# First loads in halves, rounded history numerators, and earlier convolution steps in a streaming encoder layer

## The chip, the cores and the metric

The kernel runs on the 8 cores of one Trainium2 chip, the same program on each core with other data. The metric is the device time of the slowest core in microseconds (us). A core has TensorE (matmul, "PE" in the profile, its weight loads "PEld"), VectorE ("DVE"), ScalarE ("ACT"), GpSimd ("POOL") and SyncE ("SP"), which here issues every DMA on one queue. The engines run their own instruction lists in order and meet at semaphores.

## The reference

One layer of a hybrid encoder is computed for a prompt of 1024 tokens and for 8 sample streams of 16 tokens, with width 1024. Core c owns 128 prompt tokens and one sample stream.

```
xn = RMSNorm(x);  q, k, v, o, i, f, glu, xq, gates = split(xn @ w_in)
A: mLSTM, 4 heads x 256:  num = w_inter * (q . C) + sum_s s_js v_s
   den = w_inter * (q . n) + sum_s s_js;  h = num / max(|den|, exp(-m))
B: u = ga * sigmoid(gb);  c = causal depthwise conv of u, width 31;  silu(LayerNorm(c))
C: attention of xq over 256 memory tokens, whose keys and values are RMSNorm(mem) @ w_mem_kv
x += RMSNorm(sum_b sigmoid(gate_b) * (branch_b @ w_branch_b) @ w_out)
x += RMSNorm(SwiGLU(RMSNorm(x)))
```

The history part of A is computed without keys and values of other cores' tokens: scores of the own queries against the raw rows x of the 7 history tiles (`hist_scores`), the weighted sum of those rows, U (`hist_rows`), and then per head the numerator U W_v (`hist_values`).

## The kernel before, in words

Weights come as units of 128 x 1024 float32 (512 KB), in the order of their use, into a ring of 11 places (`RAW`); SP loads unit u when unit u - 11 was used (`load_w`, L431 to L440). TensorE works through the units in order. Units 0 to 7 give the memory keys, 8 to 15 the memory values, 16 to 31 (GLU0 to GLU0 + 15) the GLU columns, then follow q, k, the turned keys, the raw rows of x, values (V0 on), the query of the cross-attention, output gates, branches, output projection and feed-forward.

Several stages split a float32 operand into a rounded high part (type F32R, copied by ScalarE) and a low part (subtracted by VectorE), and run three F32R matmuls in place of one float32 matmul: high x high, high x low, low x high. Before the change this is done for memory units 3 to 15 (`weight_high`, `weight_low`), for the history scores and for the history rows, and not for the history numerators, which are float32 matmuls of `U_X` against the value weights (L730).

**Start.** SP loads the first memory tokens (x chunks 0 and 1), then weight unit 0, then 1, and so on. VectorE scales chunk 0 into `A_mem` (L1361), ScalarE chunk 1 (L977); TensorE's unit 0 waits for w 0 and for the scaled tiles one by one. ScalarE squares each chunk of tokens (`squares`, L970), VectorE adds the squares up (`chunk_reduce`, L1326 to L1328), TensorE takes the mean in a small matmul (`chunk_mean`, L575), placed between two units by the table `NORM_AT`, and the rest of the norm follows (`chunk_var`, `chunk_diag`, `chunk_spread`, `chunk_scale`). A chunk j whose squares are due at unit n has its reduction and mean at unit n + 1. NORM_AT is 5, 7, 9, 12, 15, 18, 21, 24 and 27 for chunks 2 to 10. In each unit u of this stage VectorE's order is: low part of unit u + 4, norm steps and own scalings (`chunk_steps`), and then the scaling of the keys (`mem_scaled`, units 0 to 7, which frees the bank of the unit) or the GLU product (`glue`, odd units from 17 on).

**Convolution.** VectorE applies 31 taps to 8 channel blocks in 248 steps (`conv`, L1551; two chains run interleaved). The steps are dealt out by index: 36 ahead of the first q unit, then a few at a time between other work, the last ones among the value heads. The sample stream's 30 earlier rows (`state_conv`) are loaded into `ext` by SP late in the GLU stage (L483).

**History.** The first score tile waits until all 8 tiles of the low query part `q_lo` are written:

```
if t == 0:
    pe.wait_ge(q_low, KT)
```

`hist_rows(k)` gives one PSUM tile of U per k, alternating between two banks; ScalarE evicts it to `U_X` (L1107), and tile k waits for the eviction of k - 2. After that come the four heads in turn: own values (`head_values`, two PSUM banks, evicted by VectorE to `v_T`, L1625), numerators (`hist_values`), eviction by ScalarE (`keep_inter`). The value units V0 + 3 to V0 + 7 can be loaded only when the last tile of `hist_rows` has used the ring's places.

Of the kernel before, what the change touches and what calls it, by code (L numbers as in the profile page):

```python
# [165 lines left out]
def trunk(nc, a, o):  # L166
    ctx = ExitStack()
    with ctx:
# [57 lines left out]
        U_X = sb("U_X", [P, KT, H, P], F32, s_R)  # L226
# [26 lines left out]
        s_wa.close()  # L253
        q_lo = sb("q_lo", [P, KT, H, P], F32R)
# [44 lines left out]
        s_U.close()  # L299
        s_at = ExitStack()  # L300
# [12 lines left out]
        s_num.close()  # L313
        s_t = ExitStack()
# [31 lines left out]

        x_loaded = [sem(f"x_loaded{s}") for s in range(X_RING)]
        hist_loaded = [sem(f"hist_loaded{t}") for t in range(HT)]
        w_gained = sem("w_gained")
        w_high, w_lowered, m_high, m_lowered, mv_done = (sem(n) for n in ("w_high", "w_lowered", "m_high", "m_lowered", "mv_done"))  # L350
# [46 lines left out]
        def low_half(u):  # L397

            return lo_b[:, u - KT] if KT <= u < KT + 4 else w_low[:, raw_slot(u)]

# [28 lines left out]
        def _(sp):  # L429
# [24 lines left out]
            load_x(0)  # L454
            load_x(1)
            load_w(0)
# [15 lines left out]
            for u in range(RAW, NU):  # L472
# [48 lines left out]
        def _(pe):  # L521
# [17 lines left out]
            def mem_keys(u):  # L539

                wait_loaded(pe, u)
# [4 lines left out]
                for k in range(KT):  # L546
                    if u == 0:
                        pe.wait_ge(mem_scl[0], k + 1)
# [111 lines left out]
            def hist_scores(t):  # L660

                if t == 0:
                    pe.wait_ge(q_low, KT)
# [4 lines left out]
                for k in range(KT):  # L668
                    for i, (x, q) in enumerate(((x_hi, q_hi), (x_hi, q_lo), (x_lo, q_hi))):
# [4 lines left out]
            def hist_rows(k):  # L674

                if k >= 2:
                    pe.wait_ge(u_read, k - 1)
# [26 lines left out]
            def head_tile(h, k):  # L704

                return raw(V0 + 2 * h + k // 4).rearrange("p k c -> p (k c)").rearrange("p (k c) -> p k c", k=4)[:, k % 4]
# [251 lines left out]
        def _(act):  # L958
# [16 lines left out]
            act.wait_ge(x_loaded[1], 16)  # L975
            for k in range(KT):
                nc.scalar.activation(A_mem[:, k, P:2 * P], x_in[:, 1, k], ACT.Copy, scale=cols[:, V_MEM, k:k + 1]).then_inc(mem_scl[1], 1)  # L977
            squares(0)
# [22 lines left out]
            weight_high(SPLIT)  # L1001
            weight_high(SPLIT + 1)
# [98 lines left out]

            for k in range(KT):
# [4 lines left out]
                nc.scalar.activation(U_X[:, k].rearrange("p h c -> p (h c)"), PS[:, 2 + k % 2, :], ACT.Copy, scale=cols[:, V_MIX, k:k + 1]).then_inc(u_read, 1)  # L1107
# [32 lines left out]

            keep_inter(0)
            keep_inter(1)
            decay_exp()
# [171 lines left out]
        def _(dve):  # L1315
# [43 lines left out]
            dve.wait_ge(x_loaded[0], 16)  # L1359
            for k in range(KT):  # L1360
                nc.vector.tensor_scalar(A_mem[:, k, 0:P], x_in[:, 0, k], cols[:, V_MEM, k:k + 1], None, ALU.mult).then_inc(mem_scl[0], 1)  # L1361
# [18 lines left out]
            chunk_diag(1)  # L1380
            dve.wait_ge(n_bc, 2)
# [85 lines left out]
            def chunk_steps(u):  # L1467
# [4 lines left out]
                for j in chunk_at(u, 3):  # L1472
                    if j < 4:
                        chunk_diag(j)
                for j in chunk_at(u, 4):
# [506 lines left out]
```

## Time and profile before

| | |
|---|---|
| median of 3 runs | 618.13 us (618.05 to 639.54) |
| profiled execution | 617.36 us, span of its slowest core 615.6 us |
| cores in the profiled execution | 614.6 to 615.6 us, granted TensorE clock 0.996 to 0.998 |
| TensorE busy | 594.5 us, 97% |
| VectorE busy | 283.1 us, 46% |
| ScalarE busy | 140.3 us, 23% |
| DMA | 124.17 MB, mean 202 GB/s |

The span is the time from the first to the last instruction of the core; the run's own time is a little longer. The clock is a share of full speed. A busy TensorE is one with a matmul in flight, so that it may still be slowed by something else. The other engines are idle for more than half of the span, and their share says little: what matters is whether in some stage they finish later than TensorE needs them.

### The profile page before, as it was taken

To read this page: it belongs to the slowest core of one execution; us is meant where nothing else is said; L and a number is where in the kernel's file an instruction comes from. 1 tells how busy PE (TensorE), PEld (TensorE's weight loads), DVE (VectorE), ACT (ScalarE), POOL (GpSimd) and SP (SyncE) were. 2 spreads that over 40 slices of the span, in tenths; PEclk is the share of its full clock that TensorE was granted. 3 is DMA by queue.
4 is the path that set the end of the run, shared out by engine and by line. 5 is a ranking of instruction groups with operands and counts; after the bars stand their busy time and mean duration, and the time that the engine had idled before them with its cause. 6 is when DMAs were issued, how large, how long until landed. Compare 5 with 4: busy or idle time off the path is not lost.

```text
span 615.6 us, 10388 instructions; the slowest of 8 cores (614.6 to 615.6 us)
## 1 busy us (share of the span) xinstructions
PE 594.5 (97%) x4272; PEld 558.5 (91%) x4272; DVE 283.1 (46%) x748; ACT 140.3 (23%) x299; POOL 18.7 (3%) x44
## 2 busy tenths in 40 slices
PE   3999999999899999999999999999999999999995
PEld 3988999999888888899888899999999999999994
DVE  4577125599767989445753231211114622232003
ACT  5452221242333221101256310000022300001000
POOL 3000000000000000000000000000001000000000
PEclk9999999999999999999999999999999999999998
DMA  8985999178395000184884556688988778988821
GB/s 248 321 276 164 304 298 286 29 232 273 98 116 128 1 0 2 42 267 137 266 281 144 172 186 197 223 277 275 294 270 265 249 265 270 269 276 270 268 90 38
DMA packets 39183, 124.17 MB, mean 202 GB/s; under 512 B 9272, under 2 KB 9912, under 8 KB 38624
## 3 DMA queue, kind: packets, MB, share of 16 engines
q1 hardware_dynamic: 39136, 123.51, 65.9%
q8 instruction: 34, 0.56, 0.4%
q14 instruction: 13, 0.11, 0.1%
HBM read 121.21 MB, written 2.28 MB: 201 GB/s over the span
## 4 chain that ended last, share of the span: by engine, by line
PE 89%; DVE 4%; DMA 3%; ACT 2%; issue 1%; SPq 1%; DVEq 0%; ACTq 0%
PE PS L533 48%; PE PS L948 7%; PE PS L670 6%; PE PS L684 6%; PE PS L566 3%; PE PS L718 3%; PE PS L622 2%; PE PS L653 2%; PE PS L730 2%; DMA w_raw<-in_weights 2%; PE PS L701 2%; PE PS L855 1%; PE PS L879 1%; DMA x_in<-in_x_chunks 1%; SPq L440 1%
## 5 line engine op out<-in xcount | busy, mean ns | idle before, releaser
L533 PE MATMUL PS<-A_own,w_raw 128*128 128x144 f32 (+1 forms) x1152 | 156.0, 293 | 0.0
L533 PEld LDWEIGHTS PS<-A_own,w_raw 128*128 128x128 f32 x1152 | 150.4, 190 | 1.7 <-issue 1.5
L533 PE MATMUL PS<-f_op,w_raw 128*128 128x144 f32 x704 | 87.0, 286 | 0.0
L533 PEld LDWEIGHTS PS<-f_op,w_raw 128*128 128x128 f32 x704 | 86.5, 190 | 0.4 <-issue 0.2
L1551 DVE SCALAR_TENSOR_TENSOR c_out<-ext,taps,c_out 128x174 f32<-128x174 f32 x240 | 76.7, 390 | 0.0
L1750 DVE SCALAR_TENSOR_TENSOR ga<-g_th,PS 128x144 f32<-128x144 f32 x24 | 7.3, 305 | 81.1 <-PE PS L533 81.1
L948 PE MATMUL PS<-G_op,w_raw 128*128 128x144 f32 x352 | 43.3, 286 | 0.0
L948 PEld LDWEIGHTS PS<-G_op,w_raw 128*128 128x128 f32 x352 | 43.2, 190 | 0.0
L1769 DVE TENSOR_SCALAR y_o<-PS,cols 128x144 f32<-128x144 f32 x16 | 5.9, 368 | 50.8 <-ACT l_sq L1224 50.8
L1207 ACT ACTIVATE g_th<-PS 128x144 f32<-128x144 f32 x24 | 7.0, 290 | 92.1 <-PE PS L533 92.1
L670 PE MATMUL PS<-q_hi,x_hi 128*128 128x512 f32 x56 | 22.7, 406 | 1.6 <-DVE q_lo L1573 1.6
L1252 ACT ACTIVATE f_th<-ga 128x144 f32<-128x144 f32 x22 | 7.1, 323 | 70.4 <-DVE ga L1834 70.4
L551 PE MATMUL PS<-A_mem,w_raw 128*128 128x256 f32 x48 | 13.7, 454 | 9.2 <-DMA w_raw<-in_weights 9.2
L684 PE MATMUL PS<-P_hi,R_hi 128*128 128x512 f32 x56 | 22.4, 400 | 0.2 <-DVE w_low L1540 0.2
L1834 DVE TENSOR_TENSOR ga<-PS,rms 128x144 f32<-128x144 f32 x22 | 6.8, 307 | 33.8 <-PE PS L533 33.8
L684 PE MATMUL PS<-P_lo,R_hi 128*128 128x512 f32 x56 | 22.2, 396 | 0.0
L670 PE MATMUL PS<-q_hi,x_lo 128*128 128x512 f32 x56 | 22.1, 395 | 0.0
L670 PE MATMUL PS<-q_lo,x_hi 128*128 128x512 f32 x56 | 22.1, 394 | 0.0
L684 PE MATMUL PS<-P_hi,w_low 128*128 128x512 f32 x56 | 22.0, 394 | 0.0
L551 PEld LDWEIGHTS PS<-A_mem,w_raw 128*128 128x128 f32 x48 | 11.0, 233 | 11.2 <-issue 9.2
L533 PE MATMUL PS<-y_cv,w_raw 128*128 128x144 f32 x128 | 17.5, 290 | 0.0
L533 PE MATMUL PS<-k_T,w_raw 128*128 128x144 f32 x128 | 17.0, 286 | 0.0
(292 smaller groups left out, 874.0 us busy)
## 6 DMA issues: line engine op xcount, KB each, us to landing
w_raw<-in_weights SPq DMA_DIRECT2D x202, 512.0 KB, 5.3
w_raw<-in_x_rows SPq DMA_DIRECT2D x8, 512.0 KB, 5.4
A_hist<-in_x_chunks SPq DMA_DIRECT2D x7, 512.0 KB, 11.0
x_in<-in_x_chunks SPq DMA_DIRECT2D x3, 512.0 KB, 5.5
C_S<-in_state_c SPq DMA_DIRECT2D x1, 1028.0 KB, 9.5
out_state_s<-C_S SPq DMA_DIRECT2D x1, 1028.0 KB, 8.9
cache_kT<-in_cache_k SPq DMA_DIRECT2D x1, 1024.0 KB, 12.7
cache_v<-in_cache_v SPq DMA_DIRECT2D x1, 1024.0 KB, 10.5
```

What stands on the lines that cost most here:

```text
L533: last = nc.tensor.matmul(out_tile(out_no(u), width), raw(u)[:, k], moving(k), start=k == 0, stop=k == KT - 1)
L551: last = nc.tensor.matmul(PS[:, bank(u), 0:MEM], raw(u)[:, k], A_mem[:, k], start=k == 0, stop=k == KT - 1)
L566: last = nc.tensor.matmul(PS[:, bank(n), :], x[:, k, P * z:P * (z + 1)], w[:, :, k], start=k == 0 and i == 0, stop=k == KT - 1 and i == 2)
L622: last = nc.tensor.matmul(PS[0:n, slice_bank(t), cols_], x, (w_state_g if t < HT else w_state_in)[:, k, cols_], start=k == 0, stop=k == KT ...
L653: last = nc.tensor.matmul(PS[:, 4 + k % 4, P * h:P * (h + 1)], raw(WK0 + 2 * h + z)[:, k], q_T[:, 2 * h + z, 0:P], start=z == 0, stop=z == 1)
L670: last = nc.tensor.matmul(PS[:, t % 2, :], x[:, t % 2, k], q[:, k].rearrange("p h c -> p (h c)"), start=k == 0 and i == 0, stop=k == KT - ...
L684: last = nc.tensor.matmul(PS[:, 2 + k % 2, :], x, p[:, t].rearrange("p h c -> p (h c)"), start=t == 0 and i == 0, stop=t == HT - 1 and i == 2)
L701: last = nc.tensor.matmul(y_tile(k), raw(RO0 + r)[:, k], v_all[:, r - 1 if r else HT], start=r == 0 and k % 3 == 0, stop=r == HT and k in ...
L718: last = nc.tensor.matmul(out_tile(n, NOWN), head_tile(h, k)[:, P * c:P * (c + 1)], A_own[:, k, NH:NCOL], start=k == 0, stop=k == KT - 1)
L730: last = nc.tensor.matmul(PS[:, 2 + h % 2, 0:DH], U_X[:, k, h], head_tile(h, k), start=k == 0, stop=k == KT - 1)
L948: last = nc.tensor.matmul(out_tile(n, NOWN), raw(u)[:, j], G_op[:, k], start=k == 0, stop=k == FT - 1)
L1551: steps.mark(nc.vector.scalar_tensor_tensor(out=c_out[:, k], in0=src, scalar=taps[:, k, w:w + 1], in1=c_out[:, k], op0=ALU.mult, op1=ALU.add))
```

## The change

- The first two token chunks and weight unit 0 are each loaded in two halves of four tiles, all first halves ahead of all second halves; the consumers wait for the first half, and for the second at tile 4.
- ScalarE rounds a memory weight one unit sooner (u + 6 in place of u + 5), VectorE takes the low part one unit sooner (u + 5 in place of u + 4), and `chunk_steps` is split in two: the norm steps stand ahead of the low part, the own scalings behind it.
- 42 convolution steps move into the GLU stage, 7 behind each GLU product from unit GLU0 + 5 on; the later batches move along by 42, and the load of `state_conv` moves from behind unit GLU0 + 14 to behind unit GLU0 + 11.
- The first score tile waits for `q_lo` tile by tile.
- `U_X` becomes `U_hi` and `U_lo`, the value weights are split into high parts (`value_split` on ScalarE) and low parts (`value_low` on VectorE), and `hist_values` runs three F32R matmuls per tile. `hist_rows(k)` waits for `U_lo` of k - 2. The own values of a head are computed one head sooner. On ScalarE, the decay exponentials move ahead of the second head's eviction.

```diff
             sp.dma_start(cols[:], a["vectors"]).then_inc(vec_loaded, 16)
-            load_x(0)
-            load_x(1)
-            load_w(0)
+            halves = (slice(0, KT // 2), slice(KT // 2, KT))
+            for b, ks in enumerate(halves):
+                for j in range(2):
+                    sp.dma_start(x_in[:, j, ks, 0:P], a["x_chunks"][j][:, ks]).then_inc(x_loaded[j] if b else first_half[j], 16)
+                sp.dma_start(raw(0)[:, ks], a["weights"][0].rearrange("p (k c) -> p k c", k=KT)[:, ks]).then_inc(w_loaded[0] if b else first_half[2], 16)
             load_w(1)
...
                 load_w(u)
+                if u == GLU0 + 11:
+                    sp.dma_start(ext[:, :, NH + OWNP:S_IN], a["state_conv"]).then_inc(ext_loaded, 16)
                 if u == GLU0 + 14:
...
-                    sp.dma_start(ext[:, :, NH + OWNP:S_IN], a["state_conv"]).then_inc(ext_loaded, 16)
...
             def hist_scores(t):
                 if t == 0:
-                    pe.wait_ge(q_low, KT)
                     wait_evicted(pe, out_no(WK0 - 1))
...
                 for k in range(KT):
+                    if t == 0:
+                        pe.wait_ge(q_low, k + 1)
...
             def hist_rows(k):
                 if k >= 2:
-                    pe.wait_ge(u_read, k - 1)
+                    pe.wait_ge(u_low, k - 1)
...
+                    pe.wait_ge(u_low, KT)
                 if h > 1:
                     pe.wait_ge(inter_read, h - 1)
                 for k in range(KT):
-                    last = nc.tensor.matmul(PS[:, 2 + h % 2, 0:DH], U_X[:, k, h], head_tile(h, k), start=k == 0, stop=k == KT - 1)
+                    if k % 4 == 0:
+                        pe.wait_ge(vw_low, 2 * h + k // 4 + 1)
+                    w_hi, w_lo = value_high(h)[:, k], by_head(w_low[:, raw_slot(V0 + 2 * h + k // 4)])[:, k % 4]
+                    for i, (u, w) in enumerate(((U_hi, w_hi), (U_lo, w_hi), (U_hi, w_lo))):
+                        last = nc.tensor.matmul(PS[:, 2 + h % 2, 0:DH], u[:, k, h], w, start=k == 0 and i == 0, stop=k == KT - 1 and i == 2)
...
+            head_values(0)
             for h in range(H):
-                head_values(h)
+                if h + 1 < H:
+                    head_values(h + 1)
                 if h == 1:
                     decays(0)
                     decays(1)
                 hist_values(h)
...
-                weight_high(u + SPLIT + 2)
+                weight_high(u + SPLIT + 3)
...
+            def value_split(h):
+                if h == 0:
+                    act.wait_ge(sx_done, HT)
+                if h == 1:
+                    act.wait_ge(w_used, V0)
+                if h == 3:
+                    act.wait_ge(inter_done, 2)
+                for b in range(2):
+                    wait_loaded(act, V0 + 2 * h + b)
+                    nc.scalar.copy(value_high(h)[:, 4 * b:4 * b + 4], by_head(raw(V0 + 2 * h + b))).then_inc(vw_high, 1)
...
-                nc.scalar.activation(U_X[:, k].rearrange("p h c -> p (h c)"), PS[:, 2 + k % 2, :], ACT.Copy, scale=cols[:, V_MIX, k:k + 1]).then_inc(u_read, 1)
+                nc.scalar.activation(U_hi[:, k].rearrange("p h c -> p (h c)"), PS[:, 2 + k % 2, :], ACT.Copy, scale=cols[:, V_MIX, k:k + 1]).then_inc(u_read, 1)
+                if k == 3:
+                    value_split(0)
...
+            value_split(1)
+            value_split(2)
             keep_inter(0)
+            decay_exp()
             keep_inter(1)
-            decay_exp()
+            value_split(3)
             keep_inter(2)
...
             chunk_diag(1)
+            weight_low(SPLIT + 1)
             dve.wait_ge(n_bc, 2)
...
             for u in range(Q0):
-                weight_low(u + SPLIT + 1)
-                chunk_steps(u)
+                chunk_norms(u)
+                weight_low(u + SPLIT + 2)
+                chunk_scales(u)
                 if u == GLU0 + 15:
                     token_weights()
                 if u < KT:
                     mem_scaled(u)
                 elif u >= GLU0 and (u - GLU0) % 2:
                     glue((u - GLU0) // 2)
+                    if u > GLU0 + 3:
+                        if u == GLU0 + 5:
+                            dve.wait_ge(ext_loaded, 16)
+                            dve.wait_ge(const_loaded, 16 * 6)
+                            dve.wait_ge(glu_done, 2)
+                        conv(7 * (u - GLU0 - 5) // 2, 7 * (u - GLU0 - 3) // 2)
...
-            conv(0, 36)
+            conv(42, 78)
...
-            conv(121, 206)
+            for k in range(KT):
+                dve.wait_ge(u_read, k + 1)
+                nc.vector.scalar_tensor_tensor(out=U_lo[:, k].rearrange("p h c -> p (h c)"), in0=PS[:, 2 + k % 2, :], scalar=cols[:, V_MIX, k:k + 1],
+                                               in1=U_hi[:, k].rearrange("p h c -> p (h c)").bitcast(F32), op0=ALU.mult, op1=ALU.subtract).then_inc(u_low, 1)
+                conv(163 + 9 * k, 172 + 9 * k)
+            def value_low(h):
+                for b in range(2):
+                    dve.wait_ge(vw_high, 2 * h + b + 1)
+                    nc.vector.tensor_tensor(by_head(w_low[:, raw_slot(V0 + 2 * h + b)]), by_head(raw(V0 + 2 * h + b)),
+                                            value_high(h)[:, 4 * b:4 * b + 4].bitcast(F32), ALU.subtract).then_inc(vw_low, 1)
...
                     nc.vector.tensor_copy(v_T[:, 2 * h + c], out_tile(out_no(V0 + 2 * h, c), NOWN)).then_inc(own_dve, 1)
-                conv(206 + 12 * h, 218 + 12 * h)
+                value_low(h)
+                conv(235 + 4 * h, 239 + 4 * h)
```

## Rows read from the trace of the kernel before

**Rows 1.** Page, part 1: busy us, share of the span, instructions.

```profile
PE 594.5 (97%) x4272; PEld 558.5 (91%) x4272; DVE 283.1 (46%) x748; ACT 140.3 (23%) x299; POOL 18.7 (3%) x44
```

**Rows 2.** Waits of TensorE: waiting, releaser, us in total, times, longest.

```profile
PE PS L551 <- DMA w_raw<-in_weights: 9.2, 1, 9.2
PE PS L670 <- DVE q_lo L1573: 1.6, 1, 1.6
PE PS L575 <- DVE sq_sum L1328: 1.4, 1, 1.4
...
PE PS L823 <- DVE v L1648: 0.5, 1, 0.5
```

**Rows 3.** Time line to 37 us: start, us, engine, line, operation, [idle <-releaser].

```profile
5.96 1.66 DVE L1361 TENSOR_SCALAR A_mem<-x_in,cols 128x128 f32<-128x128 f32 x8 [4.82 <-DMA x_in<-in_x_chunks]
7.21 2.44 ACT L977 ACTIVATE A_mem<-x_in,cols 128x128 f32<-128x128 f32 x8 [4.97 <-DMA x_in<-in_x_chunks]
9.24 10.02 PE L551 MATMUL PS<-A_mem,w_raw 128*128 128x256 f32 x32 [9.24 <-DMA w_raw<-in_weights]
...
25.24 0.42 DVE L1357 TENSOR_TENSOR mk_T<-PS,s_mem 128x256 f32<-128x256 f32 x1
...
29.37 1.05 ACT L990 CAST hi_b<-w_raw 128x1024 fp32r<-128x1024 f32 x1 [1.30 <-DMA w_raw<-in_weights]
...
30.45 1.23 DVE L1370 TENSOR_TENSOR lo_b<-w_raw,hi_b 128x1024 fp32r<-128x1024 f32 x1 [0.39 <-ACT hi_b L990]
...
34.74 0.68 DVE L1326 TENSOR_TENSOR sq<-sq 128x512 f32<-128x512 f32 x1
...
36.26 0.38 PE L575 MATMUL PS<-mean_mat,sq_sum 128*128 128x1 f32 x2 [1.35 <-DVE sq_sum L1328]
```

**Rows 4.** Windows: us, engines' busy us, granted clock, DMA share, GB/s.

```profile
5.00:17.00 12.00, 7.76 (x23) 6.39 (x24) 6.65 (x16) 7.03 (x13) 0.76 (x1) 1.00 0.94 297
17.00:34.00 17.00, 17.00 (x125) 16.33 (x124) 11.92 (x19) 8.98 (x11) 1.08 (x2) 1.00 1.01 335
```

**Rows 5.** Time line of GLU units (79 to 97 us) and convolution, columns as before.

```profile
80.18 0.29 DVE L1328 TENSOR_TENSOR sq_sum<-sq 128x128 f32<-128x128 f32 x1
...
80.53 0.38 PE L575 MATMUL PS<-mean_mat,sq_sum 128*128 128x1 f32 x2
...
95.41 0.38 PE L575 MATMUL PS<-mean_mat,sq_sum 128*128 128x1 f32 x2
...
104.61 10.64 DVE L1551 SCALAR_TENSOR_TENSOR c_out<-ext,taps,c_out 128x174 f32<-128x174 f32 x34
```

**Rows 6.** Groups by line, TensorE, 9 to 14 us: busy, mean ns, idle.

```profile
L551 PE MATMUL PS<-A_mem,w_raw 128*128 128x256 f32 x11 | 5.0, 646 | 9.2 <-DMA w_raw<-in_weights 9.2
```

**Rows 7.** SP's queue, 65 to 84 us, and landing times of its loads from 65.58.

```profile
65.58 3.29 SPq L440 DMA_DIRECT2D w_raw<-in_weights  x3
...
80.70 2.84 SPq L440 DMA_DIRECT2D w_raw<-in_weights  x1
...
DMA to landing us min/median/max: 10.4/10.8/11.0
```

**Rows 8.** Time line ahead of the history scores, VectorE.

```profile
166.31 0.75 DVE L1573 SCALAR_TENSOR_TENSOR q_lo<-PS,cols,q_hi 128x512 fp32r<-128x512 f32 x1 [0.42 <-ACT q_hi L1086]
```

**Rows 9.** Chain of waits: start, us, what.

```profile
36.65 2.93 PE PS L554 x24
...
167.11 5.84 PE PS L670 x24
...
266.40 3.45 PE PS L730 x16
...
275.38 3.65 PE PS L730 x16
```

**Rows 10.** Time line at the end of the history rows, ScalarE.

```profile
262.52 0.69 ACT L1107 ACTIVATE U_X<-PS,cols 128x512 f32<-128x512 f32 x1 [4.21 <-PE PS L684]
```

**Rows 11.** Weight loads (L440) issued from 258.3 to 261.1 us, five of them.

```profile
DMA to landing us min/median/max: 3.8/6.3/8.7
```

More of the change, by code:

```diff
@@ L225, in trunk @@
         R_hi = sb("R_hi", [P, HT, KT, P], F32R, s_R)
-        U_X = sb("U_X", [P, KT, H, P], F32, s_R)
+        U_hi = sb("U_hi", [P, KT, H, P], F32R, s_R)
         s_R.close()
@@ L253, in trunk @@
         s_wa.close()
+        s_ul = ExitStack()
+        U_lo = sb("U_lo", [P, KT, H, P], F32R, s_ul)
+        s_ul.close()
         q_lo = sb("q_lo", [P, KT, H, P], F32R)
@@ L299, in trunk @@
         s_U.close()
+        s_vh = ExitStack()
+        vw_hi_b = sb("vw_hi_b", [P, 2, KT, DH], F32R, s_vh)
+        s_vh.close()
         s_at = ExitStack()
@@ L313, in trunk @@
         s_num.close()
+        s_va = ExitStack()
+        vw_hi_a = sb("vw_hi_a", [P, KT, DH], F32R, s_va)
+        s_va.close()
         s_t = ExitStack()
@@ L345, in trunk @@
         act_steps, dve_steps, pool_steps = sem("act_steps"), sem("dve_steps"), sem("pool_steps")
+        first_half = [sem(n) for n in ("x0_half", "x1_half", "w0_half")]
         x_loaded = [sem(f"x_loaded{s}") for s in range(X_RING)]
@@ L399, in low_half, with by_head, value_high @@
             return lo_b[:, u - KT] if KT <= u < KT + 4 else w_low[:, raw_slot(u)]
+        def by_head(unit):
+            return unit.rearrange("p k c -> p (k c)").rearrange("p (k c) -> p k c", k=KT // 2)
+        def value_high(h):
+            return vw_hi_b[:, (h - 1) % 2] if h else vw_hi_a
         def out_tile(n, width):
@@ L539, in mem_keys @@
             def mem_keys(u):
-                wait_loaded(pe, u)
+                if u:
+                    wait_loaded(pe, u)
+                else:
+                    pe.wait_ge(first_half[2], 16)
                 out_free(u)
@@ L547, in mem_keys @@
                     if u == 0:
+                        if k == KT // 2:
+                            wait_loaded(pe, u)
                         pe.wait_ge(mem_scl[0], k + 1)
@@ L974, in _ @@
             act.wait_ge(vec_loaded, 16)
-            act.wait_ge(x_loaded[1], 16)
+            act.wait_ge(first_half[1], 16)
             for k in range(KT):
+                if k == KT // 2:
+                    act.wait_ge(x_loaded[1], 16)
                 nc.scalar.activation(A_mem[:, k, P:2 * P], x_in[:, 1, k], ACT.Copy, scale=cols[:, V_MEM, k:k + 1]).then_inc(mem_scl[1], 1)
+            act.wait_ge(first_half[0], 16)
             squares(0)
@@ L1000, in _ @@
             mem_high(1)
-            weight_high(SPLIT)
-            weight_high(SPLIT + 1)
+            for u in range(SPLIT, SPLIT + 3):
+                weight_high(u)
             nc.scalar.mul(cols[:, V_HEAD:V_LB + 1], cols[:, V_HEAD:V_LB + 1], 0.5).then_inc(halved, 1)
@@ L1465, in glue, with conv, chunk_norms @@
                 last.then_inc(glu_done, 1)
-            def chunk_steps(u):
+            def conv(first, last):
+                for i in range(first, min(last, NTAP)):
+                    w, k = i % (2 * CW) // 2, i // (2 * CW) * 2 + i % 2
+                    src = ext[:, k, NH - CB + w:NH - CB + w + C_LEN]
+                    if w == 0:
+                        steps.mark(nc.vector.tensor_scalar(c_out[:, k], src, taps[:, k, 0:1], cols[:, V_CB, k:k + 1], ALU.mult, ALU.add))
+                    else:
+                        steps.wait(1)
+                        steps.mark(nc.vector.scalar_tensor_tensor(out=c_out[:, k], in0=src, scalar=taps[:, k, w:w + 1],
+                                                                  in1=c_out[:, k], op0=ALU.mult, op1=ALU.add))
+            def chunk_norms(u):
                 for j in chunk_at(u, 1):
@@ L1540, in row_subtract @@
                 nc.vector.tensor_tensor(w_low[:, raw_slot(RO0 + 1 + t)], raw(RO0 + 1 + t), R_hi[:, t].bitcast(F32), ALU.subtract).then_inc(row_low, 1)
-            def conv(first, last):
-                for i in range(first, min(last, NTAP)):
-                    w, k = i % (2 * CW) // 2, i // (2 * CW) * 2 + i % 2
-                    src = ext[:, k, NH - CB + w:NH - CB + w + C_LEN]
-                    if w == 0:
-                        steps.mark(nc.vector.tensor_scalar(c_out[:, k], src, taps[:, k, 0:1], cols[:, V_CB, k:k + 1], ALU.mult, ALU.add))
-                    else:
-                        steps.wait(1)
-                        steps.mark(nc.vector.scalar_tensor_tensor(out=c_out[:, k], in0=src, scalar=taps[:, k, w:w + 1],
-                                                                  in1=c_out[:, k], op0=ALU.mult, op1=ALU.add))
-            dve.wait_ge(ext_loaded, 16)
             dve.wait_ge(glu_done, KT)
             chain = {1: gate_read, 4: log_sigmoid, 5: mask, 6: sum_forget, 7: less_b, 8: all_gates, 9: all_maximum, 10: maxima, 11: ends, 12: exponents}
-            conv_at = {2: 36, 3: 40, 13: 44, 14: 48, 15: 52}
-            conv(0, 36)
+            conv_at = {2: 78, 3: 82, 13: 86, 14: 90, 15: 94}
+            conv(42, 78)
             for c in range(2 * KT):
```

12 lines of the change are left out of this document (8 added, 4 removed).

## The prediction

> **What bounds the kernel now.** I read the page's totals first: TensorE is busy for 594.5 of 615.6 us [rows 1], so a gain must shorten its work or one of its few idle stretches. Then its waits: 9.2 us ahead of the first matmul, 1.6 us for `q_lo`, 1.4 us for a sum of squares; the next is 0.5 us [rows 2]. The rest of the 21 us of idle time lies behind the last matmul and isn't touched. Then the stages that the diff touches, on the time line, by their own limits.
>
> *Start.* TensorE starts at 9.24 us, when weight unit 0 has landed; the two token chunks landed by 5.96 and 7.21 us [rows 3]. But it isn't the limit of this stage. From 17 to 34 us the DMA engines are full, share 1.01 at 335 GB/s [rows 4]; ScalarE rounds unit 8 at 29.37 after waiting for its DMA, VectorE takes its low part at 30.45 after waiting for ScalarE, and from there VectorE runs without idle time to the squares of chunk 2 at 34.74, on which the mean of that chunk waits on TensorE at 36.26, after 1.35 us of idle time [rows 3]. That mean stands between units 6 and 7, so a full DMA queue, then VectorE's order, decide when unit 7 starts.
>
> *GLU units.* TensorE never waits here, but barely: chunk 8's squares are added up by 80.18 + 0.29 = 80.47, and TensorE's mean starts at 80.53; chunk 10's mean, at 95.41, is the same pattern [rows 5].
>
> **The change part by part.**
>
> *First loads in halves.* Six 256 KB loads replace three of 512 KB, in the order x0, x1, w0, x0, x1, w0. Three quarters of a megabyte now suffices for the first matmul; the second 512 KB landed by 7.21 and the first by 5.96 [rows 3], so 768 KB land at about 6.6, and the first scaled tile of x1 is ready at 5.96 + 0.4. TensorE starts at about 6.65, 2.6 us sooner. The second halves arrive by 9.2, before k = 4 is reached: the first 11 matmul instructions take 5.0 us [rows 6], so eight take 3.6, to 10.3.
>
> Does the 2.6 us survive? Bytes in the queue are unchanged, so unit 8 still lands near 29.3. With low parts one unit sooner, VectorE then owes, from 30.45: low 8, keys 3, low 9, keys 4, low 10, keys 5, squares 2. Before it owed the same with one scaling of keys fewer. The pair low part plus scaling takes about 1.47 us (1.23 and 0.42, overlapped by 0.1 or more [rows 3]), three pairs end at 34.86, against 34.74. Chunk 2's mean therefore starts at 36.4, not earlier. TensorE meets it after idling: unit 4 waits for bank 0, whose scaling (25.24 to 25.66 [rows 3]) stands behind a low part that waits for its DMA, so about 1.4 us there, and about 2.8 us at the mean. Putting norm steps ahead of low parts helps little, as low 10 has moved a unit up and still precedes them. Later, unit 15's low part is ready one unit sooner and a wait of about 0.2 us goes. I take 0.0 for the start: +0.1 and -0.1. Bounds: -2.6 if all of the earlier start arrives; +0.6 if the 1.57 MB of halves move at 297 GB/s, the rate of 5 to 17 us, instead of 335 [rows 4].
>
> Short loads could also cost a fixed time each. The rows speak against it: of two equal loads issued in turn, the second landed 1.25 us after the first [rows 3], so they overlap. The Trainium skill ("DMA: Bandwidth & Descriptors", section "Bandwidth") says to batch transfers to a MiB or more, and its fit in "Anatomy of one DMA" has about 2.0 us fixed per DMA (for the GpSimd queue); three more loads at that would be an estimated +6 us on this sum.
>
> *Convolution moved into the GLU stage.* 42 of 248 steps leave VectorE's later batches, seven behind each GLU product from the third pair on (u = 21, 23, ..., 31). A step takes 10.64/34 = 0.31 us [rows 5], seven take 2.2. The cover: VectorE idles there. But it works in order, and the norm steps of a unit come after the convolution of the unit before. Chunks 8 and 10 are summed in units 22 and 28, straight behind the convolution of 21 and 27: their sums end 2.2 us later, at 80.47 + 2.2 = 82.7, and TensorE's mean, which precedes unit 23 (29), had 0.06 us to spare [rows 5]. Two new waits of 2.15 us: +4.3. Chunk 9 falls in unit 25, an even distance behind; its sum then ends some 0.2 us before its mean: nothing. Token weights stand behind one such batch and keep about 0.3 us in hand. Bounds: 0 if the order hides it; with the state rows late, below, +7.
>
> The first batch waits for the state rows. Their load moves on SP's queue to behind unit 27's, whose neighbours are issued from 65.58 and land 10.4 to 11.0 us later [rows 7]: so it lands by some 78.5, before 79.0. It passes ahead of units 28 to 31 and one history chunk; the last of them, unit 31's, was issued at 80.70 [rows 7], so at 11 us it is there by 92, and unit 28, the first, starts five units of 14.88/6 = 2.48 us behind 80.53 [rows 5], at 92.9. Nothing.
>
> *Score tile waits tile by tile.* The last `q_lo` is finished at 167.06 and the first score matmul starts at 167.11 [rows 9], after 1.6 us of idle time [rows 2]. Now k = 0 can start at once; k = 7 is reached 7/8 of 5.84 us [rows 9] later, long after 167.06. The row transposes behind tile 0 still find all `q_lo` done. -1.5.
>
> *Rounded numerators.* Per head 16 float32 instructions of 256 columns took 3.45 us, once 3.65, 14.0 in all; 24 rounded ones of the same shape took 2.93 in the chain, their first after a wait [rows 9]. I take 2.9: 14.0 - 11.6 = -2.4 (bounds -2.8 and -2.3). What feeds them: ScalarE's two roundings a head (1.05 each [rows 3]) and VectorE's two subtractions (1.23), plus eight `U_lo` (0.75, as `q_lo` [rows 8]). In the row stage a tile comes every 4.21 + 0.69 = 4.9 us [rows 10], and TensorE now waits for `U_lo` two tiles back: 0.69 + 0.75 + nine convolution steps (2.8) fits. At the end it doesn't quite: `U_X` 7 ends at 263.21 [rows 10], `U_lo` 7 at 263.96, nine steps at 266.8, and only then the copy of `v_T` at 267.1, while the second head's values, now one head sooner, want that bank at 266.40 [rows 9]: +0.7. Later heads: the value loads that `U_X` 7's matmuls release are issued from 258.3 to 261.1 and land 3.8 to 8.7 us later [rows 11], by 262.1 for head 1 and 269.8 for head 3; decays stay put, and head 3's low parts, held up behind the decay exponentials on ScalarE, come about 1 us ahead of need; if that cover goes it costs what they are late. Sum -1.7.
>
> **Sum:** 0.0 + 4.3 - 1.5 - 1.7 = +1.1 on the profiled 617.36 us (span 615.6), 618.5; the median of the runs shown is 0.77 above that execution, so 619.2.
>
> **The rivals.**
> 1. *The earlier start arrives.* If loads of units 4 to 10 land 2.6 us sooner, or VectorE's tail isn't what chunk 2 waits for: 616.6. For it, the largest wait of all [rows 2]; against it, the full DMA engines [rows 4]. 0.12.
> 2. *The new GLU waits don't come*, because the sums of squares run ahead of the convolution: the change then does what it says at no price, 614.9. Against it, program order and the 0.06 us of slack [rows 5]. 0.10.
> 3. *Slower: TensorE's rate drops after the new gaps.* After 9.24 us of idle time the first 11 instructions took 5.0 us, 646 ns each [rows 6], spaced 0.455 us where the numerators' were spaced 3.45/16 = 0.216 [rows 9], though the granted clock of 5 to 17 us reads 1.00 (2.4 GHz) [rows 4]: that is 2.6 us a time. The new gaps of 1.4, 2.8 and twice 2.15 us lie between that and the 1.35 us one behind which units ran at full rate (2.93 us for 24 [rows 9]). It decides from the first gap that triggers it: 621.8 for one, 629.6 for all four. The Trainium skill ("TensorE: Matmul & The Clock Gate", "What's actually happening") has half rate as the default state, which activity lifts and idling restores; by that rule, with the loss worked out above, the longest gap would be the first to pay. 0.10.
> 4. *State rows land late.* Behind the queue they might need 3 us more than I take, and VectorE's first batch, so chunk 8, waits: 621 to 622. 0.06.
>
> **How the numbers follow.** Forecast 0.62: 619.2. From 615.2 to 622.4 the range holds the forecast with its bounds, rivals 1 and 4, and rival 3 with one gap; it leaves out rival 2 and rival 3 with more gaps, under 0.2. Over 2% (12.4 us, about what a measurement of this kernel can tell from no change) is reached by no single case: faster 0.01; slower 0.02, for all gaps and an unforeseen wait together; same 0.97.
>
> **What would show it.** After: TensorE's first wait 6.6 us instead of 9.2; unit 7 still near 36.8; two waits of some 2 us on the sum of squares, behind units 22 and 28; no wait on `q_lo`; four blocks of 24 instructions of 2.8 to 2.9 us for the numerators; 0.7 us of wait on `v_T`. It is wrong if the first GLU product comes 2 us earlier, if chunks 8 and 10 show no wait, if matmuls behind a gap are spaced twice as far, or if the numerators wait on low parts.

## The result, and the profile after

The changed kernel took 640.92 us (640.57 to 642.18 in four runs), the kernel before, on the same chip, 618.53 us (618.05 to 639.54): ratio 1.0363, 95% interval 1.0339 to 1.0386. The forecast was 619.2 us, with a range up to 622.4. This ratio, like that of e16 below, sets runs of the change in which the clock of some cores had fallen against the runs of the kernel before near 618 us.

Most of this is not time that the edit's own steps take. In each of the four runs two of the four pairs of neighbouring cores (0 and 1, 2 and 3, and so on) had a granted clock near 0.95 on average. In runs without such a pair, on three chips, the same kernel took 622.7 to 624.1 us in the mean, 2.8 to 4.2 more than the kernel before beside it (below). The profiled run, span and mean clock by core:

```profile
core 0: 637.8 us, clock 0.949
core 1: 638.3 us, clock 0.951
core 2: 620.3 us, clock 0.991
core 3: 616.1 us, clock 0.993
core 4: 620.8 us, clock 0.985
core 5: 620.9 us, clock 0.988
core 6: 639.4 us, clock 0.945
core 7: 638.5 us, clock 0.946
```

Cores 0, 1, 6 and 7 end 17 to 23 us behind the others. Windows of core 6, the slowest (columns: busy us and instructions of PE, PEld, DVE, ACT, POOL, then granted clock, DMA share, GB/s):

```profile
core 6: us, PE busy (x) PEld busy (x) DVE busy (x) ACT busy (x) POOL busy (x), PEclk, DMA share, GB/s
...
10.00:180.00 170.00, 164.50 (x976) 156.62 (x976) 100.19 (x263) 49.48 (x83) 7.86 (x11) 0.81 0.66 210
180.00:600.00 420.00, 417.94 (x3064) 391.34 (x3064) 189.74 (x479) 93.90 (x211) 5.41 (x9) 1.00 0.64 196
```

From 10 to 180 us the clock is 0.81 and TensorE issues 976 matmuls; core 3, at 0.99, issues 1140 in the same stretch. After that the clock is 1.00 again, though TensorE is as busy as before (417.94 of 420 us). So core 3 is the core on which the steps of the prediction are to be read. Its waits of TensorE (waiting, releaser, us in total, times, longest), against [rows 2]:

```profile
PE PS L578 <- ACT A_mem L1014: 8.9, 1, 8.9
PE PS L602 <- DVE sq_sum L1383: 4.7, 3, 2.0
PE PS L746 <- DVE v_T L1702: 0.7, 1, 0.7
```

The `q_lo` wait of 1.6 us is gone, a `v_T` wait of 0.7 is there, and sums of squares are waited for three times instead of once. Two of the three are new; the third, 0.7 us for chunk 2, was there before. Time line of TensorE on core 3 in the GLU stage, against [rows 5]:

```profile
80.80 0.38 PE L602 MATMUL PS<-mean_mat,sq_sum 128*128 128x1 f32 x2 [1.96 <-DVE sq_sum L1383]
81.05 9.08 PE L555 MATMUL PS<-A_own,w_raw 128*128 128x176 f32 x48
89.97 0.28 PE L602 MATMUL PS<-mean_mat,sq_sum 128*128 128x1 f32 x2
90.11 7.41 PE L555 MATMUL PS<-A_own,w_raw 128*128 128x176 f32 x48
99.54 0.38 PE L602 MATMUL PS<-mean_mat,sq_sum 128*128 128x1 f32 x2 [2.03 <-DVE sq_sum L1383]
```

The means of chunks 8 and 10 wait 1.96 and 2.03 us, that of chunk 9 (89.97) does not, as forecast. But the 48 matmuls behind the first gap take 9.08 us, and the same 48 behind chunk 9's mean 7.41: 1.67 us more. The granted clock says why (columns: stretch, length, PE busy and count, clock, DMA share, GB/s):

```profile
81.05:81.50 0.45, 0.45 (x5) 1.00 0.54 142
...
82.00:82.40 0.40, 0.40 (x3) 0.50 0.87 280
...
84.80:85.20 0.40, 0.40 (x3) 0.50 1.03 399
...
85.60:86.00 0.40, 0.40 (x5) 1.00 1.11 451
```

About 1 us after TensorE took up work again, at 80.80, the clock fell to 0.50 (1.2 GHz), stayed there for about 3.4 us, and came back. VectorE in front of the first gap:

```profile
76.84 0.41 DVE L1521 SCALAR_TENSOR_TENSOR ext<-gb,ga 128x160 f32<-128x160 f32 x2 [4.52 <-ACT gb L1062]
77.17 0.65 DVE L1531 TENSOR_SCALAR c_out<-ext,taps,cols 128x174 f32<-128x174 f32 x2
77.73 1.64 DVE L1534 SCALAR_TENSOR_TENSOR c_out<-ext,taps,c_out 128x174 f32<-128x174 f32 x5
79.28 0.68 DVE L1381 TENSOR_TENSOR sq<-sq 128x512 f32<-128x512 f32 x1
```

Seven convolution steps stand between the GLU product and chunk 8's sum: 79.28 - 77.17 = 2.1 us, the wait within 0.2.

The later parts behaved as forecast. The chain of waits on core 3 has the first score tile at 5.58 us behind no wait. The four numerator blocks (start, us, line, instructions) stand against 3.45 to 3.65 us in [rows 9]:

```profile
273.53 2.85 PE PS L763 x24
...
281.89 3.05 PE PS L763 x24
...
289.09 2.86 PE PS L763 x24
...
292.06 2.94 PE PS L763 x24
```

### The profile page after: what moved, and what is told of

It reads as the page before. It is cut to its first block, busy times and chain, and to the rows that moved or that the text cites. A ratio compares the mean times of both kernels' runs of the same rounds, so it can differ in the third digit from the quotient of the medians.

```text
span 639.4 us, 10487 instructions; the slowest of 8 cores (616.1 to 639.4 us)
## 1 busy us (share of the span) xinstructions
PE 618.1 (97%) x4304; PEld 582.3 (91%) x4304; DVE 298.7 (47%) x764; ACT 148.3 (23%) x307; POOL 20.6 (3%) x44
## 4 chain that ended last, share of the span: by engine, by line
PE 88%; DVE 5%; DMA 3%; ACT 1%; SPq 1%; issue 1%; DVEq 0%
PE PS L555 47%; PE PS L983 7%; PE PS L698 6%; PE PS L712 6%; PE PS L593 4%; PE PS L649 3%; PE PS L680 2%; PE PS L746 2%; PE PS L763 2%; DMA w_raw<-in_weights 2%; PE PS L729 2%; DVE c_out L1534 1%; DMA x_in<-in_x_chunks 1%; PE PS L890 1%; PE PS L914 1%
## 5 line engine op out<-in xcount | busy, mean ns | idle before, releaser
L555 PE MATMUL PS<-A_own,w_raw 128*128 128x144 f32 (+1 forms) x1152 | 170.7, 310 | 0.0
L555 PEld LDWEIGHTS PS<-A_own,w_raw 128*128 128x128 f32 x1152 | 164.8, 204 | 1.7 <-issue 1.5
L746 PE MATMUL PS<-A_own,w_raw 128*128 128x144 f32 x128 | 16.6, 288 | 0.7 <-DVE v_T L1702 0.7
```

The lines of the kernel that those rows point to most:

```text
L555: last = nc.tensor.matmul(out_tile(out_no(u), width), raw(u)[:, k], moving(k), start=k == 0, stop=k == KT - 1)
L746: last = nc.tensor.matmul(out_tile(n, NOWN), head_tile(h, k)[:, P * c:P * (c + 1)], A_own[:, k, NH:NCOL], start=k == 0, stop=k == KT - 1)
```

## Experiments

Each kernel ran beside the kernel before on the same chip: e1 to e4 on chip A, e5 to e8 on B, e9 to e12 on C, and e13 to e17 on D (e16 after the others, with runs of its own of the kernel before). The letters of the theories are those of each text. A fallen pair is a pair of neighbouring cores that both had a mean granted clock under 0.97 in a run. The time is the median of all runs, or their range where half of them or more had a fallen pair. Two measures are given beside it: the ratio to the kernel before with its interval, and, since the slowest core carries the accidents of eight, the mean span of all cores whose mean clock was at least 0.97, less that of the kernel before on that chip ("mean core"). The unaltered change itself came out between +3.0 and +3.6 by the mean core, so differences of half a microsecond are within its scatter.

| kernel | what differs | us | ratio | mean core |
|---|---|---|---|---|
| e4 | the change, unaltered | 622.8 to 671.2 | none | +3.5 |
| e1 | change, first loads whole | 623.02 | 1.0042 (1.0024 to 1.0060) | +2.1 |
| e2 | before, halved loads alone | 621.24 | 1.0028 (1.0015 to 1.0042) | +1.4 |
| e3 | change, TensorE starts late | 622.42 | 1.0041 (1.0022 to 1.0060) | +2.0 |
| e8 | the change, unaltered | 624.19 | 1.0071 (1.0051 to 1.0091) | +3.6 |
| e5 | change, convolution behind the norms | 617.65 | 0.9962 (0.9946 to 0.9978) | -2.6 |
| e6 | e5, first loads whole | 616.24 | 0.9944 (0.9929 to 0.9959) | -3.7 |
| e7 | before, with the convolution in the GLU stage and its state rows loaded sooner | 627.48 | 1.0125 (1.0110 to 1.0140) | +6.0 |
| e12 | the change, unaltered | 622.2 to 650.1 | 1.0042 (1.0026 to 1.0057) | +3.0 |
| e9 | e6, chunk 2's norm a unit later | 613.76 | 0.9896 (0.9882 to 0.9911) | -4.6 |
| e10 | e6, score tile waits for all | 617.20 | 0.9951 (0.9938 to 0.9964) | -2.2 |
| e11 | e6, numerators in float32 | 617.44 | 0.9952 (0.9935 to 0.9970) | -2.4 |
| e17 | e9 again, another chip | 614.2 to 640.8 | none | -4.4 |
| e13 | e9, score tile waits for all | 615.4 to 666.0 | 0.9965 (0.9946 to 0.9985) | -2.4 |
| e14 | e9, numerators in float32 | 615.4 to 664.8 | none | -2.8 |
| e15 | e9, halved loads | 636.2 to 687.1 | none | -4.1 |
| e16 | the change, unaltered | 639.2 to 720.0 | 1.0375 (1.0331 to 1.0420) | +3.0 |

### Whose is the clock of 0.81? (e1 to e4, e8, e12, e16)

e4, e8, e12 and e16 are the change as it is; e1 undoes its first part, e2 makes that part alone, e3 keeps it but starts late:

```diff
 # e1, against the change (the other consumers of first_half likewise)
-            for b, ks in enumerate(halves):
...
+            load_x(0)
+            load_x(1)
+            load_w(0)
 # e3, against the change, ahead of TensorE's unit 0
+            for s in (x_loaded[0], x_loaded[1], first_half[2], w_loaded[0]):
+                pe.wait_ge(s, 16)
```

> The changed kernel once more, unaltered. Seen so far: in each of its four runs two pairs of cores show a granted clock of 0.95 in the mean, 0.81 from about 11 to 20 us on until 175 to 190 us, and a time of 640.6 to 642.2 us; a core without it took 616.1 to 620.9. Theory A (the change brings this on, by what it does ahead of the fall, the first loads and the earlier start of TensorE): 640 to 642 us again in nearly every run, pairs of cores at 0.95, while the kernel before stays at 618 in most of its runs beside it. Theory B (it comes by chance or by the chip, whatever the kernel): the share of runs with cores at 0.95 is the same in this kernel and in the kernel before, and both have runs near 618. Theory C (the change brings it on by its later parts, the order of norm steps and low parts or the waits in the GLU stage): as A here.

> The changed kernel with the first loads whole again (x0, x1, w0 of 512 KB each and one wait for each), all else as changed. Theory A: no stretch at 0.81, every core at 616 to 621 us, time 618 to 622 us; the two waits of 2 us on the sums of squares of chunks 8 and 10 stay, each followed by some 3 us at half rate on some cores. Theory B: as often at 0.95 as the kernel before and the changed kernel beside it. Theory C: 640 us in nearly every run.

> The kernel before with nothing but the first loads in halves. Theory A: pairs of cores at 0.81 from about 15 us on, time 636 to 642 us in nearly every run; a core without it 614 to 616 us. Theory B: as often slow as the kernel before beside it. Theory C: 616 to 619 us, no core at 0.95.

> The changed kernel, loads in halves, but TensorE waits for all six halves before its first matmul, so that it starts near 9.2 us and never pauses in unit 0. It tells two forms of theory A apart. If the earlier or uneven start of TensorE brings the fall of the clock: 618 to 622 us, no core at 0.95. If the smaller loads themselves do (or the scalings that run beside the first matmuls): 640 us. Theories B and C as for the unaltered kernel.

> The unaltered change, timed beside the others on the same chip. Theory A (two waits and two dips): 1.004 to 1.008 where no core shows the clock of 0.81, as on the chip of the first experiments. Theory C (the granted clock of pairs of cores falls to 0.81 because of the change): half or more of the pairs of cores fall, in every run, as in the first four runs, and the kernel before, on the same chip, stays free of it. Theory D (it falls by chip and chance, whatever the kernel): the share of pairs that fall is about that of the kernel before in this call, near one in ten as on the chip before, or, if this is a chip of the first sort, high for both.

> The unaltered change once more, on whatever chip this is. Theory A: 1.005 to 1.008 against the undisturbed runs of the kernel before. Theory C (the change brings the clock of 0.81 on pairs of cores): half the pairs in every run, as in its first four runs. Theory D (chip and chance): few pairs, as in the calls since (3 of 32 pairs of this kernel, 10 of 128 of the kernel before), unless the kernel before shows many on this chip as well.

> The unaltered change once more. Theory A: 1.004 to 1.008 against the undisturbed runs of the kernel before. Theory C (the change brings the clock of 0.81): two of four pairs of cores fall in every run, and none for the kernel before. Theory D (chip and chance): the share of fallen pairs is about the same for both kernels, about one in ten or, on a chip like the first, high for both.

Measured, as fallen pairs of all pairs in all runs:

| chip | kernel before | other kernels, first loads whole | kernels with halved first loads | of these the unaltered change |
|---|---|---|---|---|
| A | 10 of 96 | 5 of 40 (e1) | 8 of 96 (e2, e3, e4) | 2 of 16 (e4) |
| B | 0 of 32 | 0 of 32 (e6, e7) | 3 of 36 (e5, e8) | 1 of 16 (e8) |
| C | 6 of 44 | 0 of 64 (e9, e10, e11) | 4 of 32 (e12) | 4 of 32 (e12) |
| D | 30 of 96 | 25 of 100 (e13, e14, e17) | 37 of 60 (e15, e16) | 18 of 28 (e16) |

On D the kernel before itself had a median of 640.3 and, beside e16, 644.1 us, and the change 642.4. Cores of the profiled run of e16:

```profile
core 0: 665.1 us, clock 0.900
...
core 2: 620.3 us, clock 0.993
core 3: 616.2 us, clock 0.993
core 4: 639.0 us, clock 0.949
...
core 6: 638.1 us, clock 0.950
```

So the low clock is not the change's own: the kernel before has it on three of the four chips, and on D, where it is common, both kernels lie near 640 us. Theory A of the first four texts, that the change brings it on in nearly every run, falls: half or more of the runs of e4, e8 and e12 have no fallen pair. Chip and chance carry most of it, with one reservation. The share is higher with halved first loads on B, C and D, and not on A; whether they make a fall likelier stays open. So does why the first four runs lost 8 of 16 pairs.

### The convolution in the GLU stage (e5, e6, e7)

```diff
 # e5, against the change; e6 is e5 with the first loads whole
                 chunk_scales(u)
+                if u > GLU0 + 5 and u % 2 == 0:
...
+                    conv(7 * (u - GLU0 - 6) // 2, 7 * (u - GLU0 - 4) // 2)
                     glue((u - GLU0) // 2)
-                    if u > GLU0 + 3:
...
-                        conv(7 * (u - GLU0 - 5) // 2, 7 * (u - GLU0 - 3) // 2)
...
-            conv(42, 78)
+            conv(35, 78)
 # e7, against the kernel before: the lines of conv that e5 removes, the later batches moved along by 42, the load of state_conv behind unit GLU0 + 11
```

> The changed kernel with one thing moved: the 42 convolution steps of the gated stage stand behind the norm steps of the even units, instead of ahead of them behind the gate product of the odd units. Theory A (the time that is left over, apart from the clock of pairs of cores, is two waits of TensorE of 2.0 us on the sums of squares of chunks 8 and 10, each followed by 3.4 us at half the granted clock that cost 1.7 us): both waits and both dips go, about 7 us less than the unaltered change on the cores that show both; ratio to the kernel before 0.997 to 1.002. Theory B (the rounded numerators or the new order of norm steps and low parts cost it, the waits only uncover it): ratio stays at 1.004 or above.

> As e5_conv_behind, and the first two chunks and the first weight come whole, as in the kernel before. Theory A (waits in the gated stage): ratio 0.994 to 0.997, the 1.5 us of the score tiles and the 1.7 us of the numerators are then left as a gain; and if the halved loads cost the 1.7 us that they cost alone, this kernel is that much below e5_conv_behind. Theory B: 1.002 or above.

> The kernel before with one part of the change alone: 42 convolution steps go from behind the history scores into the gated stage, behind the gate product of the odd units, and the state rows of the convolution are loaded three units earlier. Theory A: two waits of TensorE of about 2.0 us on the sums of squares, and after each 3.4 us at half clock, so 4.3 to 7.6 us more: ratio 1.007 to 1.012. Theory B: no change, 0.998 to 1.002.

The text of e5 says that all 42 steps stay in the stage. They don't: five batches of seven stand there, and the last seven steps go behind it, to the 36 that followed already.

e5 is 1.05% under e8 on the same chip, 6.2 us on the mean core. That agrees with the two gaps and one dip of the time line: 1.96 + 2.03 + 1.67 = 5.7 us. On core 3 of e5 the means come without idle time and the blocks of 48 at full rate:

```profile
81.84 0.38 PE L602 MATMUL PS<-mean_mat,sq_sum 128*128 128x1 f32 x2
82.09 7.41 PE L555 MATMUL PS<-A_own,w_raw 128*128 128x176 f32 x48
...
96.73 0.38 PE L602 MATMUL PS<-mean_mat,sq_sum 128*128 128x1 f32 x2
```

e7 shows the other direction: this part alone costs 6.0 us on the mean core. Its core 4, TensorE:

```profile
83.91 0.38 PE L576 MATMUL PS<-mean_mat,sq_sum 128*128 128x1 f32 x2 [2.19 <-DVE sq_sum L1329]
84.16 9.08 PE L534 MATMUL PS<-A_own,w_raw 128*128 128x176 f32 x48
...
102.65 0.38 PE L576 MATMUL PS<-mean_mat,sq_sum 128*128 128x1 f32 x2 [2.02 <-DVE sq_sum L1329]
```

Theory A holds: 5.7 to 6.2 us come from the place of seven convolution steps in VectorE's order. Its dips are one, not two: in the profiled runs of e4 and e8 the 48 matmuls took longer than 7.41 us (8.99 to 10.26) behind the first gap on 14 of 16 cores, and behind the second, as long, on none. The first gap was longer than 2.1 us on two cores of e8 (2.68 and 3.02), where VectorE waited 0.63 and 0.97 us for the state rows; in e7 two cores waited 0.65 and 1.86 us for them, so not all of its 6.0 us is the order.

### Chunk 2's wait, and a faster kernel (e9, e17)

```diff
-NORM_AT = (None, None, 5, 7, 9, 12, 15, 18, 21, 24, 27)
+NORM_AT = (None, None, 6, 7, 9, 12, 15, 18, 21, 24, 27)
```

> e6_conv_behind_full with the norm of chunk 2 set one unit later (squares at unit 6, mean behind unit 7). What is left in e6_conv_behind_full of waits on sums of squares is the one of chunk 2, 1.2 to 2.6 us by core near 36 us, on some cores with 3.4 us at half clock behind it (1.7 us). Theory A (TensorE runs ahead of the squares there, and the gap costs its length and the dip): the wait goes, 1 to 4 us less, ratio 0.988 to 0.993. Theory E (up to 45 us TensorE is fed by the loads, whatever order the norms have): the wait goes and its time comes back as a wait on weights, ratio stays within 0.2% of 0.9944.

> e9_mean_later once more, to stand beside the three kernels of this call on the same chip: 613 to 615 us, ratio 0.988 to 0.991.

What is left of waits on sums of squares on core 0, first in e6, then in e9:

```profile
PE PS L594 <- DVE sq_sum L1372: 2.6, 1, 2.6
```

```profile
PE PS L594 <- DVE sq_sum L1372: 0.7, 1, 0.7
```

All eight cores of e9 have a mean clock of 0.996 to 0.998, against 0.994 at the lowest in e6. The mean core gains only 0.9 us, the slowest one 2.5 (616.24 to 613.76, on two chips, each beside a kernel before near 620): in the profiled run of e6 three of eight cores had 3.4 us at half clock behind chunk 2's wait and five did not, in that of e9 none had, and the slowest is the one that counts. e9 is the fastest kernel of this study, 1.04% under the kernel before. e17, the same kernel on a chip where many pairs fell, took 614.23 us in its one run without a fallen pair, the kernel before 617.59 to 618.44 in its three.

### The three smaller terms (e10, e11, e13, e14, e15)

```diff
 # e10 against e6, e13 against e9
                 if t == 0:
+                    pe.wait_ge(q_low, KT)
...
-                    if t == 0:
-                        pe.wait_ge(q_low, k + 1)
 # e11 against e6, e14 against e9; value_split, value_low and U_lo are left out
-        U_hi = sb("U_hi", [P, KT, H, P], F32R, s_R)
+        U_hi = sb("U_hi", [P, KT, H, P], F32, s_R)
...
+                    last = nc.tensor.matmul(PS[:, 2 + h % 2, 0:DH], U_hi[:, k, h], head_tile(h, k), start=k == 0, stop=k == KT - 1)
 # e15 against e9: the halved first loads of the change
```

> e6_conv_behind_full with one part of the change undone: the first history score tile waits for all eight low parts of the queries at once, as in the kernel before. Theory A (the tiles' own waits are worth the 1.5 us by which the wait on the low parts shrank): the 1.6 us wait comes back, 1.5 us more than e6_conv_behind_full, ratio 0.9965 to 0.998. Rival: TensorE waits later in the stage for the row parts or the products instead, so nothing is lost; ratio 0.994.

> e6_conv_behind_full with one part of the change undone: the history numerators are kept whole in float32 and multiplied with the value weights in one pass of float32, as in the kernel before; the splits into high and low parts on ScalarE and VectorE go with it, the order of the head products stays. Theory A (rounded numerators take 2.4 us off TensorE and bring back a wait of 0.7 us on the last value rows): 1.7 us more than e6_conv_behind_full, ratio 0.9965 to 0.999. Rival (the numerators cost more than they bring): less than e6_conv_behind_full, ratio under 0.993.

> e9_mean_later with the first history score tile waiting for all low parts of the queries at once, as in the kernel before. Theory A (the term of -1.5 us is right): 1.5 us more than e17_mean_later_again, a ratio higher by 0.0024. Rival (TensorE gets there by as much later in another wait): no difference, under 0.0008.

> e9_mean_later with the numerators kept whole in float32 and multiplied in one pass, as in the kernel before. Theory A (the term of -1.7 us is right): 1.7 us more than e17_mean_later_again, a ratio higher by 0.0028. Rival (the splits cost VectorE and ScalarE what TensorE gains): no difference or lower.

> e9_mean_later with the first two chunks and the first weight loaded in two parts, as in the change. Theory A (the term 0.0 is right: up to 45 us the weights decide, the earlier start is given back): within 0.0015 of e17_mean_later_again. Rival 1 (the halves cost the 1.7 us that they cost alone in e2_only_halves): a ratio higher by 0.0028. Rival 2 (with the wait of chunk 2 gone, the earlier start arrives): lower by 0.002 to 0.004.

e10 and e11 ran on another chip than e6, and their ratios lie within the interval of e6's: inconclusive by themselves. Beside e17, on one chip, the mean core is slower by 2.0 us in e13 and by 1.6 in e14, so within the scatter the tiles are worth the 1.5 forecast and the numerators the 1.7. e13's trace has the 1.6 us wait on `q_lo` back. e14 and e15 had one run without a fallen pair and none, so their slowest cores say little; by the mean core e15 is 0.3 us slower, which is within the scatter.

Where chunk 2's mean is not moved, the halves cost more: 1.4 us in e2, 1.3 from e1 to e4, 1.1 from e6 to e5. e3 tells why. It keeps the halves and only starts TensorE later, and comes to +2.0, as e1 with whole loads does (+2.1), against +3.5 for e4 on the same chip. First wait of TensorE and its waits on sums of squares on core 3, first in e3, then in e4:

```profile
PE PS L578 <- ACT A_mem L1016: 12.5, 1, 12.5
PE PS L602 <- DVE sq_sum L1385: 4.0, 2, 2.0
```

```profile
PE PS L578 <- DMA w_raw<-in_weights: 9.7, 1, 9.7
PE PS L602 <- DVE sq_sum L1383: 6.4, 3, 2.4
```

No core of e3's trace waits over 0.7 us for chunk 2, and none runs at half clock behind it; in e4's five of eight do. So it is the earlier start that costs: TensorE reaches chunk 2's mean before VectorE, and behind the longer gap the clock falls. In e2 the gap is 1.0 to 4.2 us; the two cores with 1.0 and 1.7 us kept their clock, and the six with 2.7 or more ran 3.4 us at half clock behind it, one of them twice that. Halves also change how two neighbouring cores share the loads. Cores 2 and 3 of e2 from 0 to 17 us (length, clock, DMA share, GB/s):

```profile
0.00:17.00 17.00, 1.00 0.88 244
...
0.00:17.00 17.00, 1.00 0.78 217
```

In all traces the cores of 28 of 36 pairs are 15 GB/s or more apart with halved loads, and of 6 of 40 with whole ones. The core with less waits longer for chunk 2; first core 2, then core 3:

```profile
PE PS L583 <- DVE sq_sum L1339: 1.7, 1, 1.7
```

```profile
PE PS L583 <- DVE sq_sum L1339: 4.0, 1, 4.0
```

The clock behind that wait, in the same stretch of core 2 and of core 3 (length, busy and count of TensorE, clock, DMA share, GB/s):

```profile
39.20:42.60 3.40, 3.40 (x16) 1.00 1.03 307
...
39.20:42.60 3.40, 3.40 (x19) 0.53 1.00 318
```

That the rates split by pairs is shown; why halved loads bring it was not tried, and by e3, whose pairs are up to 31 GB/s apart, the split costs little by itself.

## Why the prediction was wrong

Two steps failed. The sum put nothing for a fall of the clock on some cores, which brought the measured time 18.5 us above the range. And it let the matmuls behind new gaps run at full rate, which left the terms of the start and of the GLU stage too small: without fallen pairs the change cost 2.8 to 4.2 us on the slowest core, for the 1.1 forecast.

- *The clock of pairs of cores* was in no case. Nothing in the profile of before bore on it but the longest of its three runs, 639.54 us, against 618.05 and 618.13; the profiled execution had all cores at 0.996 or above. That run was evidence that this chip could cost any kernel 21 us, and the forecast left it aside.
- *GLU stage, +4.3.* The waits were right, the term was mis-sized. They came at 1.96 and 2.03 us for the 2.15 forecast, but the first brought 3.4 us at half clock, which cost 1.67, so the whole is 5.7 to 6.2.
- *Start, 0.0.* TensorE's first matmul came at 6.5 to 8.9 us on the eight cores, against 9.2 to 11.1 before, and chunk 2's mean took that back, as forecast. But the longer wait there brought the half clock too, on 6 of 8 cores of e2 and 5 of 8 of e4, and the term is 1.1 to 1.4, more than the bound of +0.6. e3 and e1 differ by 0.1 us, so three more loads cost nothing by themselves, and the +6 us set beside the sum did not come.
- *Score tile, -1.5, and numerators, -1.7.* Both held: -2.0 and -1.6 by the mean core, the four blocks at 2.85 to 3.05 us, the 0.7 us wait on `v_T`.
- *Rival 3* had the mechanism, and 0.10. It was weighed down by a gap of 1.35 us behind which the rate held [rows 3, 9]; that row said nothing of 2 us. Its price of 2.6 us was read behind 9.24 us of idle time, where the granted clock reads 1.00 [rows 4, 6]; it is not the price of a gap of 2 us, which cost 1.67. Its order held in e2, where the gaps of 2.7 us or more paid and the shorter ones did not, and failed in the GLU stage, where of two equal gaps the first paid and the second did not. The rule cited there, of the Trainium skill ("TensorE: Matmul & The Clock Gate", "What's actually happening"), half rate restored by idling, agrees with the trace at the first gap (0.50 behind it) and not at the second, as long, which shows no dip.
- *Rivals 1 and 4.* The earlier start did not arrive. The state rows came late on some cores only: two of eight in e8, by 0.63 and 0.97 us, and none in the traces of the result, e4 and e12.

On the cores that kept their clock the parts add up: 5.7 + 1.2 - 2.0 - 1.6 = +3.3 us, where the unaltered change measured +3.0 to +3.6 on the mean core and +2.8 to +4.2 on the slowest. The new order of roundings, low parts and norm steps was not undone by itself; the sum leaves little for it.

## What to carry to other kernels

Work put into an engine's idle time costs nothing only if it stands behind, and not ahead of, the next thing another engine waits for: the convolution steps cost 6 us ahead of the sums and left no gap behind them. An engine that starts sooner than its stage can follow only moves its idle time, and the place to which it moves can cost more: with the same loads, TensorE started later (e3) was 1.5 us faster. A short new gap on TensorE is to be charged with its length and, as a likely case, with the clock that it loses. Before a difference is put down to an edit, look at the granted clock of every core, for the kernel before as well.

## What the hardware showed

- A gap of 1.96 us on a TensorE at full clock was followed on most cores by 3.4 us at half clock, though TensorE was working again. Length alone does not decide it. In all traces, on cores that had kept their clock, 0 of 43 gaps of 0.6 to 1.5 us at chunk 2 were followed by half clock, 18 of 32 gaps of 1.5 to 2.5 us and 16 of 18 longer ones; the first GLU gap (1.96 us or more) was on 44 of 54 cores, the second (2.02 us) on 1 of 54, and the 1.56 us for `q_lo` on 0 of 40.
- The clock of 0.81 came to pairs of cores, in the profiled run of the result for some 160 to 175 us, and left while TensorE was as busy; the other pair of the die kept a mean of 0.985 or more. The Trainium skill ("TensorE: Matmul & The Clock Gate", "Seeing it yourself") has a current limit that takes a whole die to 13/16 once three of its cores run dense matmuls, and holds it while the load lasts. The level agrees (0.81). The extent and the duration agree in a few runs, as one of the kernel before on C, with a mean of 0.81 to 0.82 on all four cores of a die and 724.75 us. In most they do not: in most runs on A, B and C every one of the eight cores had a mean clock of 0.985 or more.
- Two cores of a pair shared the loads of the first 17 us unevenly, as 251 and 221 GB/s on cores 0 and 1 of e2, more often when these came in halves: 28 of 36 pairs were 15 GB/s or more apart, against 6 of 40 with whole loads.
